# Two-layer hybrid decoder trunk on eight cores: spilling the residual by pairs of rows, forming operand sums on VectorE, and seeding one product's banks with another's

## The diff under test

Four things are done together. The spill goes out in pairs of rows and per column block while the output projection still runs (rows 0 to 9), and the last six rows follow per column block. The plain blocks' accumulators move from the space of `h` to four rows of the tensor that held the output projection's operands, so they wait for no spill. All six operand sums and both halves of T3 are formed by VectorE, one sum ahead of each of the later plain steps, and GpSimd only issues loads there. In the seven-product cycles ScalarE copies P1's result from banks A into banks B (`seed`), P2 accumulates onto it, and ScalarE reads the finished quarter C11 out of B; before, ScalarE copied P1 to SBUF and VectorE added it to P2.

```diff
@@ -360,15 +359,15 @@
         Hf = lambda o, n: h_t[:, o:o + n]
         Hb = lambda o, n: h_t[:, o:o + n // 2].bitcast(BF16)
-        acc_v = lambda i, a, n: Hf(ACC_O + (2 * i + a) * (WB - 12), n)
-        acc2 = lambda i: Hf(ACC_O + 2 * i * (WB - 12), 2 * (WB - 12)).rearrange("p (a w) -> p a w", a=2)
+        plain_acc = lambda l: CT[l][:, 10:14, :].rearrange("p k w -> p (k w)").bitcast(F32)
+        acc_v = lambda l, i, a, n: plain_acc(l)[:, (2 * i + a) * (WB - 12):(2 * i + a) * (WB - 12) + n]
+        acc2 = lambda l, i: plain_acc(l)[:, 2 * i * (WB - 12):2 * (i + 1) * (WB - 12)].rearrange("p (a w) -> p a w", a=2)
         wq = lambda l: WQMAX - 8 * l
         z0 = lambda l: W - 4 * wq(l)
...
         quad = lambda l, j, a, side: up_row(l, j, a).rearrange("p (c w) -> p c w", c=2)[:, :, side * wq(l):(side + 1) * wq(l)]
         snap2 = lambda l, j: Hf(S2_O + j % 2 * 2 * WQMAX, 2 * wq(l)).rearrange("p (c w) -> p c w", c=2)
-        snap1 = lambda l: Hf(S1_O, 2 * wq(l)).rearrange("p (c w) -> p c w", c=2)
         snap4 = lambda l: Hf(S4_O, 2 * wq(l)).rearrange("p (c w) -> p c w", c=2)
         wsum = lambda j, i: Hb(WSUM_O + (3 * (j % 2) + i) * 512, 1024)
@@ -719,6 +718,11 @@
                     ws[j] = [next(number) for _ in range(2)]
                     A[j] = pair_of_banks((l, "A", j), next_pair())
+                    if j == PLAIN:
+                        B[j] = pair_of_banks((l, "B", j), 2)
+                    else:
+                        banks.take_pair((l, "B", j), 2)
+                        B[j] = ps_t[:, 2:4, :]
                     weights(ws[j][0])
                     w = wb_t[:, ws[j][0] % NWB, 0:1024]
@@ -726,20 +730,18 @@
                     E[j] = pair_of_banks((l, "E", j), next_pair())
                     p.wait_ge(*v_wsum.at(l, j, 3))
-                    p.wait_ge(*v_quad.at(l, "T3"))
-                    p.wait_ge(*g_sum.at(l, "T3"))
+                    p.wait_ge(*v_quad.at(l, "T3", 1))
                     quarter(l, j, "P7", E[j], wb_t[:, ws[j][1] % NWB, 0:1024], lambda c: x_quad(l, 0, c, 1), True)
 
                 def P6(j):
-                    p.wait_ge(*a_quad.at(l, "snap1", j))
+                    p.wait_ge(*a_quad.at(l, "seed", j))
                     p.wait_ge(*v_wsum.at(l, j, 2))
-                    p.wait_ge(*g_sum.at(l, "T", 2, 1))
+                    p.wait_ge(*v_quad.at(l, "T", 2, 1))
                     quarter(l, j, "P6", A[j], wsum(j, 1), lambda c: xsum(l, 1, c), False)
 
                 def P2(j):
-                    B[j] = pair_of_banks((l, "B", j), 2)
                     p.wait_ge(*v_wsum.at(l, j, 4))
-                    quarter(l, j, "P2", B[j], wb_t[:, ws[j][0] % NWB, 1024:2048], lambda c: x_quad(l, 8, c, 0), True)
+                    quarter(l, j, "P2", B[j], wb_t[:, ws[j][0] % NWB, 1024:2048], lambda c: x_quad(l, 8, c, 0), False)
                     filled.note("w", ws[j][0])
 
@@ -754,7 +756,7 @@
                 def P4(j):
                     p.wait_ge(*v_quad.at(l, "C22", j))
-                    p.wait_ge(*g_sum.at(l, "T", 3, 1))
+                    p.wait_ge(*v_quad.at(l, "T", 3, 1))
                     weights(ws[j][1])
                     quarter(l, j, "P4", E[j], wb_t[:, ws[j][1] % NWB, 1024:2048], lambda c: xsum(l, 2, c), False)
@@ -1026,10 +1028,9 @@
                     key = (l, "up", j, i, b)
                     a.wait_ge(*filled.at(*key))
-                    a.wait_ge(*s_st[0].at(l))
                     if acc_free[i3] is not None:
                         a.wait_ge(*v_act.at(*acc_free[i3]))
-                    e.activation(out=acc_v(i3, i, n), in_=bank_of(key)[:, 2:2 + n], func=AF.Identity, scale=cs("ffw", (l * FC + j) * 6 + 3 * i + 2)).then_inc(*a_tap.up(l, j, i, b))
+                    e.activation(out=acc_v(l, i3, i, n), in_=bank_of(key)[:, 2:2 + n], func=AF.Identity, scale=cs("ffw", (l * FC + j) * 6 + 3 * i + 2)).then_inc(*a_tap.up(l, j, i, b))
                     if i == 0 and behind:
                         silu(l, *behind)
@@ -1040,16 +1041,18 @@
                 lo, hi = fb(l, b)
                 a.wait_ge(*(v_tap.at(l, j, "sample") if b == 2 else v_tap.at(l, j, 0, b)))
-                e.activation(out=acc_v(i3, 0, hi - lo), in_=acc_v(i3, 0, hi - lo), func=AF.Silu).then_inc(*a_gate.up(l, "ffn", j, b))
+                e.activation(out=acc_v(l, i3, 0, hi - lo), in_=acc_v(l, i3, 0, hi - lo), func=AF.Silu).then_inc(*a_gate.up(l, "ffn", j, b))
 
             def copied_quad(l, name, j, out, bank):
                 e.activation(out=out, in_=bank, func=AF.Identity).then_inc(*a_quad.up(l, name, j))
 
-            def snap_1(l, j):
+            def seed(l, j):
                 a.wait_ge(*filled.at(l, "P1", j))
-                if j - 1 >= PLAIN:
-                    a.wait_ge(*v_quad.at(l, "C11", j - 1))
-                copied_quad(l, "snap1", j, snap1(l), banks_of(l, "A", j))
+                if j > PLAIN and down_pair(j - 1) is not None:
+                    a.wait_ge(*v_down.at(l, "down", *tiles_of(j - 1)[-1]))
+                elif j > PLAIN:
+                    a.wait_ge(*a_quad.at(l, "C11", j - 1))
+                copied_quad(l, "seed", j, banks_of(l, "B", j), banks_of(l, "A", j))
 
             def snap_2(l, j):
@@ -1063,17 +1066,17 @@
                 copied_quad(l, "snap4", j, snap4(l), banks_of(l, "A", j))
 
-            def upper(l, j):
-                a.wait_ge(*filled.at(l, "P3", j))
+            def upper(l, j, side):
+                a.wait_ge(*filled.at(l, "P3" if side else "P2", j))
                 if j - 2 >= PLAIN:
                     a.wait_ge(*v_tap.at(l, j - 2, "state"))
-                copied_quad(l, "C12", j, quad(l, j, 0, 1), banks_of(l, "A", j))
-                quad_freed(l, "A", j, a_quad)
+                copied_quad(l, ("C11", "C12")[side], j, quad(l, j, 0, side), banks_of(l, "BA"[side], j))
+                quad_freed(l, "BA"[side], j, a_quad)
 
             def tap_row(l, j, i):
                 n = W - fb(l, 0)[0]
                 if i == 0:
-                    a.wait_ge(*v_quad.at(l, "C11", j))
+                    a.wait_ge(*a_quad.at(l, "C11", j))
                     a.wait_ge(*a_quad.at(l, "C12", j))
                     a.wait_ge(*(v_act.at(l, j - 2) if j - 2 >= PLAIN else v_act.at(l, PLAIN - 1, 2)))
@@ -1098,17 +1101,18 @@
                 for cur, prev, older in cycles():
                     if cur is not None:
-                        snap_1(l, cur)
+                        seed(l, cur)
                     if older is not None:
                         silu_row(l, older)
                     if prev is not None:
-                        upper(l, prev)
+                        upper(l, prev, 1)
                         tap_row(l, prev, 0)
                     if cur is not None:
...
                         tap_row(l, prev, 1)
                     if cur is not None:
+                        upper(l, cur, 0)
                         snap_4(l, cur)
                     else:
...
@@ -1473,14 +1477,6 @@
                 if not side:
                     quad_freed(l, "E", j, v_quad)
-
-            def upper(l, j):
-                v.wait_ge(*filled.at(l, "P2", j))
-                v.wait_ge(*a_quad.at(l, "snap1", j))
-                if j - 2 >= PLAIN:
-                    v.wait_ge(*v_tap.at(l, j - 2, "state"))
-                e.tensor_tensor(out=quad(l, j, 0, 0), in0=banks_of(l, "B", j), in1=snap1(l), op=ALU.add).then_inc(*v_quad.up(l, "C11", j))
-                quad_freed(l, "B", j, v_quad)
 
             def tap_row(l, j, i):
@@ -1511,8 +1507,17 @@
                 e.tensor_tensor(out=CT[l][:, j % 16, lo:W], in0=row_acc(j, 0)[:, 0:n], in1=row_acc(j, 1)[:, 0:n], op=ALU.mult).then_inc(*v_act.up(l, j))
 
+            def row_sum(l, i, p):
+                v.wait_ge(*v_row.at(l, "n", KC - 1, p + 1))
+                v.wait_ge(*filled.at(l, "ss", "n", 2))
+                if i:
+                    v.wait_ge(*v_quad.at(l, "T", i, p))
+                x, y = ((x_quad(l, 0, p, 1), x_quad(l, 0, p, 0)), (x_quad(l, 8, p, 1), xsum(l, 0, p)), (x_quad(l, 8, p, 0), xsum(l, 1, p)))[i]
+                e.tensor_tensor(out=xsum(l, i, p), in0=x, in1=y, op=ALU.subtract).then_inc(*v_quad.up(l, "T", i + 1, p))
+
             def ffn(l):
                 behind, left = None, list(range(0, KC, 4))
+                sums_left = [(i, p) for p in range(2) for i in range(3)]
                 ffn_hist(l, 0)
                 for js, b in plain_steps():
@@ -1523,9 +1528,14 @@
                                 k = left.pop(0)
                                 norm_rows(l, 2, range(k, k + 4))
+                        if not left and sums_left and (j, b) != (0, 1):
+                            row_sum(l, *sums_left.pop(0))
                         behind = taps(l, j, b, behind)
+                while sums_left:
+                    row_sum(l, *sums_left.pop(0))
                 v.wait_ge(*filled.at(l, "up", PLAIN - 1, 1, 2))
```

(39 more changed lines are left out.)

## What the kernel has to compute

```python
def trunk_layer(h, ...):
    hn = rmsnorm(h, norm_mix)
    z = hn @ w_in
    ...
    h = h + jnp.concatenate([y_a, y_b, y_c], axis=-1) @ w_out      # output projection

    # ---- gated ConvFFN ----
    hn = rmsnorm(h, norm_ffn)
    up = hn @ w_up                                             # (B, S, 2*D_FF)
    upc, new_ffn = causal_dwconv(st_ffn, up, ffn_conv)         # width 3
    h = h + (jax.nn.silu(upc[..., :D_FF]) * upc[..., D_FF:]) @ w_down

    # ---- per-layer input embedding ----
    gate = jax.nn.sigmoid(rmsnorm(h, norm_ple) @ ple_gate)
    h = h + (p_i @ ple_proj) * gate
    return h, ...
```

## The kernel as it stood

| what | value |
|---|---|
| time, median of 3 runs | 2991.01 us |
| profiled execution, its own time | 2987.98 us |
| its span (slowest core; all cores 2977.9 to 2986.4) | 2986.4 us |
| TensorE busy | 2877.9 us (96%) |
| VectorE busy | 1917.6 us (64%) |
| ScalarE busy | 963.2 us (32%) |
| GpSimd busy | 579.9 us (19%) |
| mean granted clock of TensorE, slowest core | 0.987 |
| whole-block spill transfers of layer 0, issue to landing, medians by size | 28.1 us (2912 KB), 11.3 us (2752 KB) |
| GpSimd's operand sums (L1739), one of them | 3.7 to 4.1 us |

### Its profile

One profiled execution on the slowest core, in us unless ns is written; L12 is line 12 of the kernel. 1 busy time (PEld: TensorE's weight loads), 2 busy tenths in 40 slices (PEclk: granted clock), 3 DMA queues, 4 the chain that ended last, 5 costly groups with the idle time before them and its releaser, 6 DMA issues.

```text
span 2986.4 us, 58893 instructions; the slowest of 8 cores (2977.9 to 2986.4 us)
## 1 busy us (share of the span) xinstructions
PE 2877.9 (96%) x22059; PEld 2069.6 (69%) x22059; DVE 1917.6 (64%) x3083; ACT 963.2 (32%) x1528; POOL 579.9 (19%) x765
## 2 busy tenths in 40 slices
PE   7899997899999999999999999979999999999997
PEld 4566664777777777776666666548777777777664
DVE  3475438776767776765544853477777777777556
ACT  4132122333223222245541412224222332223465
POOL 0130145100000000024322302440000000001631
PEclk9999998999999999999999999989999999999998
DMA  8645657477887787686356357664787877876833
GB/s 195 146 76 83 105 100 162 83 152 184 201 187 186 191 196 179 169 174 122 57 110 129 63 89 114 123 137 87 183 198 182 194 194 191 202 185 137 179 68 129
DMA packets 180389, 436.31 MB, mean 146 GB/s; under 512 B 40848, under 2 KB 76432, under 8 KB 180112
## 3 DMA queue, kind: packets, MB, share of 16 engines
q0 software_dynamic: 70016, 213.48, 42.4%
q1 hardware_dynamic: 105072, 212.10, 23.3%
q10 hardware_dynamic: 5024, 6.98, 0.8%
HBM read 535.62 MB, written 102.48 MB: 214 GB/s over the span
## 4 chain that ended last, share of the span: by engine, by line
PE 88%; DVE 4%; DMA 3%; issue 2%; ACT 1%; POOL 1%; SPq 0%; DVEq 0%; ACTq 0%; POOLq 0%
PE ps L477 45%; PE ps L709 35%; PE ps L672 6%; DMA wb<-w_up 2%; PE ps L578 2%; DVE xa L1394 1%; DVE xb L1394 1%; DMA h<-xT 1%; POOL U L1739 1%; DVE h L1573 0%; DMA wb<-w_in 0%; DVE wb L1464 0%; SPq L1821 0%; DMA xb<-U 0%; ACT L911 0%
## 5 line engine op out<-in xcount | busy, mean ns | idle before, releaser
L477 PE MATMUL ps<-xa,wb 128*128 128x364 bf16 (+7 forms) x4800 | 747.0, 315 | 38.8 <-DMA wb<-w_in 15.7
L477 PE MATMUL ps<-xb,wb 128*128 128x364 bf16 (+5 forms) x4800 | 739.6, 314 | 17.5 <-DVE xb L1394 11.8
L477 PEld LDWEIGHTS ps<-xa,wb 128*128 128x128 bf16 x4800 | 468.1, 98 | 298.9 <-issue 51.8
L477 PEld LDWEIGHTS ps<-xb,wb 128*128 128x128 bf16 x4800 | 468.7, 98 | 271.2 <-issue 24.7
L1495 DVE SCALAR_TENSOR_TENSOR h<-h,cstt 128x1056 f32<-128x1056 f32 (+1 forms) x328 | 425.9, 1298 | 66.5 <-ACT h L1083 48.6
L1046 ACT ACTIVATE h<-ps 128x540 f32<-128x540 f32 (+1 forms) x328 | 201.2, 614 | 768.5 <-PE ps L709 768.4
L1684 POOL DMA_DIRECT2D wb<-w_up x176 | 95.5, 543 | 1300.4 <-PE ps L709 1279.9
L709 PE MATMUL ps<-U,h 128*128 128x270 bf16 (+1 forms) x2624 | 332.0, 278 | 10.4 <-ACT h L1046 9.4
L709 PEld LDWEIGHTS ps<-U,h 128*128 128x128 bf16 x2624 | 257.0, 98 | 58.5 <-issue 11.2
L1083 ACT ACTIVATE h<-h,cstt 128x1072 f32<-128x1072 f32 (+1 forms) x164 | 192.8, 1176 | 291.7 <-DVE h L1473 284.0
L1473 DVE TENSOR_TENSOR h<-ps,h 128x540 f32<-128x540 f32 (+1 forms) x164 | 116.1, 708 | 221.1 <-PE ps L709 205.4
(11 more groups left out here) (164 smaller groups left out, 2763.2 us busy)
## 6 DMA issues: line engine op xcount, KB each, us to landing
wb<-w_up POOLq DMA_DIRECT2D x176, 512.0 KB, 8.0
wb<-w_in POOLq DMA_DIRECT2D x68, 512.0 KB, 7.4
h<-hspill SPq DMA_DIRECT2D x64, 536.0 KB, 5.7
hspill<-h SPq DMA_DIRECT2D x64, 536.0 KB, 5.0
h<-hspill SPq DMA_DIRECT2D x64, 520.0 KB, 5.8
hspill<-h SPq DMA_DIRECT2D x64, 520.0 KB, 4.0
wb<-w_down POOLq DMA_DIRECT2D x64, 512.0 KB, 9.0
wb<-w_out POOLq DMA_DIRECT2D x32, 512.0 KB, 6.2
```

Source lines behind the costliest of these rows:

```text
L477: ins = e.matmul(out, lhsT=lhs(k), rhs=rhs(k), start=first and k == ks[0], stop=key is not None and k == ks[-1])
```

## A guess before measuring

TensorE bounds the seven-product cycles, VectorE the stretch before them: 7 plus 9.9 plus about 10 minus 9.0 gives 18 us per layer, 36 us for two, 2991 to 2955 us; predicted 2956 us, range 2938 to 2975 us.

## On the chip

New time over old: 0.9898, so faster.

The changed kernel takes 2961.57 us (median of 4 runs) against 2992.72 us for the kernel before; the ratio is 0.9898, 95% interval 0.9876 to 0.9921: about 1.0% faster. The predicted time was 2956 us. The profiled execution took 2960.69 us.

A forecast was written before the change was run, and what follows sets the result against it.

The forecast's parts named there:

- Nothing changes in the steady cycles: Seven-product cycles: TensorE, busy 626.00 of 626 us, sets the time; moving one bank read to ScalarE changes nothing.
- The feared way to a slower time: All 82 cycles: seed copy waits for VectorE to empty shared banks; 1 us each gives 3037 us; chance 0.03.
- The spill, about 7 us per layer: Before the up-projection: ten of sixteen rows spilled earlier, so its first weights land some 7 us sooner.
- Contention, 9.9 us per layer against 9.0 us of added work: Eight VectorE normalizing operations lose 9.9 us beside GpSimd's sums; VectorE's added sums and second difference cost 9.0 us.
- The held-back weight loads: Fourth channel block: GpSimd, freed of sums, issues weights earlier, shortening TensorE's 9.37 us wait before the product at 535.80.
- The seed copy costs nothing: Seven-product cycles: the copy takes the first snapshot's place in ScalarE's order; VectorE and ScalarE have room; no change expected.
- the term of 10 us per layer: Between output projection and first seven-product cycle: about 10 us gained from other contended operations and the weight wait together.

## Review

### Why the prediction was right, and where its steps missed

**The cause of the outcome.** Between the output projection and the seven-product cycles, each layer lost time because two-source operations on GpSimd ran beside VectorE's normalization, and because the first up-projection weights shared the DMA engines with the spill of the whole residual. Putting only the operand sums back on GpSimd cost 23.4 us of the 30.3 us gained; putting only the whole-block spill back cost 12.3 us; and undoing only the seed copy (ScalarE's copy of the first quarter product P1 into the banks where P2 accumulates) made the kernel 5 to 7 us faster, so it works against the other two. 23.4 and 12.3 less 6.8 us make 28.9 us; by the ratios to the kernel before the same sum is 34 us. So the three parts account for the gain within what the runs leave open. The accumulators' new place was not tried alone, and what it is worth is not shown.

**Nothing changes in the steady cycles: held.** TensorE was busy 626.00 of 626 us before and is after, at full granted clock. Taking 21 us of work from VectorE there bought nothing. The feared way to a slower time, that the copy into the shared banks would wait for VectorE in each of 82 cycles, did not come about. (By the code the copy waits for a down product only in the cycle after each of the 32 pairs of a layer, 64 cycles in all.)

**The spill, about 7 us per layer: nearly right.** TensorE's wait for the first weights fell from 8.4 to 1.2 us, but later loads now come late by a little each, and with the spill put back alone the loss was 12.3 us, 6 us per layer.

**Contention, 9.9 us per layer against 9.0 us of added work: the mechanism was right.** Eight normalizing operations took 14.01 us while GpSimd formed sums, and 4.16 us after the change. With VectorE still forming all sums and three such operations merely added on GpSimd, holding back no load, they took 13.74 us and the kernel 17.9 us more. The Trainium skill, "SBUF — State Buffer", section "Who interferes with whom", says that a VectorE instruction with two SBUF inputs contends with a GpSimd instruction that reads SBUF, and that one with at most one SBUF input does not, outside VectorE's two-port modes. The trace of the kernel before agrees on both sides, in the second run of sums of layer 0:

```profile
502.12 3.20 DVE L1447 TENSOR_TENSOR xb<-h 128x344 bf16<-128x344 f32 x1
...
505.09 8.22 POOL L1739 TENSOR_TENSOR U<-xa,U 128x2160 bf16<-128x2160 bf16 x2
505.24 2.49 DVE L1428 SCALAR_TENSOR_TENSOR h<-ps,cstt,h 128x364 f32<-128x364 f32 x4
...
507.65 1.85 DVE L1447 TENSOR_TENSOR xb<-h 128x364 bf16<-128x364 f32 x1
...
511.80 1.91 DVE L1447 TENSOR_TENSOR xb<-h 128x364 bf16<-128x364 f32 x1
...
519.65 0.53 DVE L1447 TENSOR_TENSOR xb<-h 128x364 bf16<-128x364 f32 x1
520.10 2.45 DVE L1428 SCALAR_TENSOR_TENSOR h<-ps,cstt,h 128x344 f32<-128x344 f32 x4
...
522.47 0.50 DVE L1447 TENSOR_TENSOR xb<-h 128x344 bf16<-128x344 f32 x1
```

The product of two SBUF operands (L1447) takes 3.20 us beside GpSimd and 0.50 us without it. The taps (L1428), which read one operand from PSUM, take 2.49 us for four in the midst of the sums, and 2.45 us for four at 520.10 us when GpSimd is idle. Behind them GpSimd's half of the last difference, T3, did the same to a sum of weight halves:

```profile
524.36 0.69 DVE L1464 TENSOR_TENSOR h<-wb 128x1024 bf16<-128x1024 bf16 x1 [0.18 <-DMA wb<-w_up]
...
524.59 4.58 POOL L1779 TENSOR_TENSOR xa<-xa 128x2160 bf16<-128x2160 bf16 x1 [9.18 <-PE ps L477]
...
525.15 4.57 DVE L1464 TENSOR_TENSOR wb<-wb 128x1024 bf16<-128x1024 bf16 x1
529.65 0.68 DVE L1464 TENSOR_TENSOR h<-h,wb 128x1024 bf16<-128x1024 bf16 x1
```

In layer 0 of the kernel before, VectorE thus lost 9.9 us in the eight normalizing operations, 5.4 us in the three products and 3.9 us in the weight sum, 19.2 us in all. That is why giving it 9.0 us of work in exchange pays.

**The held-back weight loads: wrongly weighted.** The prediction gave about 10 us per layer to VectorE's other contended operations and to a shorter wait for weights: it laid part of the 9.37 us for which TensorE waited before the second quarter product on weights that GpSimd issued late. The first row of the last view already showed that VectorE, when it reached them, waited only 0.18 us. 3.9 of the 9.37 us are the weight sum beside T3, and the other contended operations alone, 5.4 and 3.9 us, make up 9.3 of the 10 us. So this term had about the right size, but in part for the wrong reason. In the kernel after the loads go out at 489.59 us, right when the buffer is free, and waits of 5.26 and 1.06 us for VectorE stand at this place all the same. What the late loads cost by themselves was not measured.

**The seed copy costs nothing: wrong.** The prediction expected no change from it, because VectorE and ScalarE have room in the steady cycles (they are busy 448 and 180 of 626 us) and the copy stands where the first snapshot stood. It missed two things. At the first block the copy's target banks are still held by plain products, so in layer 0 TensorE waits 5.26 us before P1 and 1.06 us behind it, where the kernel without the copy starts P1 at once and waits 3.98 us behind it. And ScalarE's read of the finished quarter C11 lengthens the loop between VectorE and ScalarE, in the cycles of layer 1 without a down product, from 12.71 to 13.20 us, over TensorE's 12.60 us. Together this is 7.5 us by the traces; the kernel without the copy was 6.8 us faster, 5 us by the ratios.

This one missing term is the size of the whole miss: without the copy the kernel took 2953.91 us, against the 2956 us predicted, and with it 2961.57 us. The gains were rated about right. That they came out so near has some luck in it, since the term of 10 us per layer was not split into its parts and one of its reasons was wrong.

### What to carry to other kernels

Work moved from an idle engine to a busy one can shorten the stretch, if the idle engine's accesses slow the busy one: compare the same operation with and without the neighbour at work before counting the busy shares. When a wait is blamed on a load, look at the first user's wait for that load (here 0.18 us) rather than at the time of its issue. When an accumulator takes over another one's banks, check the first use and the shortest cycle, not only the steady one.

### What the runs showed of the hardware

In layer 0 of the kernel after, TensorE waited 5.26 us and then took 3.76 us for the 16 products of P1; it waited 1.06 us more and took 3.76 us for the next 16. The granted clock of both was 0.50 of the full 2.4 GHz, that is the lower level, 1.2 GHz. In the kernel without the seed copy the same P1 came straight behind other products, at granted clock 1.00, and took 2.00 us. So here a wait of 5 us was paid for again: the two groups together took 3.5 us longer than at the full clock, where the second takes 2.03 us.

One operation of VectorE with two operands in SBUF took over six times as long when a two-operand operation of GpSimd ran: 3.20 us against 0.50 us, and 4.57 us against 0.69 us. With one operand in PSUM no such difference showed (2.49 against 2.45 us for four).
